# Whole-row weight conversion, the gelu product on VectorE, six gate tiles and earlier first loads in an eight-core backbone block

**Trace summary.** The page is one execution under the profiler, slowest core; times in us unless marked ns, Lnnn a source line. Parts: engine busy times, 40 slices in busy tenths (PEclk is TensorE's granted clock), DMA queues, the critical chain, the costliest instruction groups (busy, mean ns, idle before and its releaser), DMA issues. The chain is left out here.

```text
span 2780.9 us, 37324 instructions; the slowest of 8 cores (2726.2 to 2780.9 us)
## 1 busy us (share of the span) xinstructions
PE 2370.3 (85%) x11736; PEld 1094.0 (39%) x11736; DVE 1368.2 (49%) x1785; ACT 1127.5 (41%) x1919; POOL 720.2 (26%) x577
## 2 busy tenths in 40 slices
PE   0784598899988854999969999998998999999896
PEld 0441333334433321455424444443443444444342
DVE  0774757887888782777712222221333222222143
ACT  0775867776777770445522222221112222222011
POOL 0000024422334210222333333331123333333022
PEclk9896899988899986999979999999999999999998
DMA  9436298999956438888633434344973434343684
GB/s 171 137 122 178 65 175 130 130 118 147 136 114 108 94 65 260 270 260 255 223 105 91 105 94 106 93 104 113 311 261 90 106 93 107 91 104 90 198 267 146
DMA packets 283342, 405.62 MB, mean 146 GB/s; under 512 B 72176, under 2 KB 204144, under 8 KB 283024
## 3 DMA queue, kind: packets, MB, share of 16 engines
q1 hardware_dynamic: 182448, 297.25, 37.7%
q0 software_dynamic: 99600, 102.85, 22.0%
q10 hardware_dynamic: 1104, 3.15, 0.4%
HBM read 285.23 MB, written 114.96 MB: 144 GB/s over the span
## 5 line engine op out<-in xcount | busy, mean ns | idle before, releaser
L1522 PE MATMUL ps<-H,rgn 128*128 128x512 bf16 (+1 forms) x3520 | 650.1, 345 | 62.5 <-ACT U L1586 26.7
L1687 POOL TENSOR_TENSOR DG<-I,FCQ 128x2048 bf16<-128x2048 bf16 x88 | 316.8, 3621 | 663.0 <-PE ps L1539 656.8
L1522 PEld LDWEIGHTS ps<-H,rgn 128*128 128x128 bf16 x3520 | 301.1, 98 | 420.9 <-issue 93.1
L1627 DVE CAST U<-ps 128x512 bf16<-128x512 f32 (+1 forms) x220 | 125.9, 597 | 550.7 <-PE ps L1522 310.1
L1586 ACT ACTIVATE U<-ps 128x512 bf16<-128x512 f32 (+1 forms) x220 | 109.9, 524 | 585.2 <-PE ps L1522 309.0
L1539 PE MATMUL ps<-UT,DG 128*128 128x512 bf16 x1408 | 324.8, 388 | 12.7 <-DMA UT<-U 12.4
L1668 DVE SCALAR_TENSOR_TENSOR P<-ps,FBQ,GTG 128x512 bf16<-128x512 f32 x176 | 132.0, 751 | 221.0 <-PE ps L1539 215.8
L1539 PEld LDWEIGHTS ps<-UT,DG 128*128 128x128 bf16 x1408 | 134.2, 98 | 183.1 <-issue 20.0
L1614 ACT ACTIVATE GTG<-ps,FBQ 128x512 f32<-128x512 f32 x176 | 120.9, 687 | 191.0 <-DVE P L1668 137.5
L1560 PE MATMUL ps<-rgn,PB 128*128 128x512 bf16 x704 | 157.8, 386 | 9.1 <-DMA rgn<-wd_s 9.1
L1560 PE MATMUL ps<-wdh,PB 128*128 128x512 bf16 x704 | 153.9, 379 | 0.0
(11 more groups left out here) (174 smaller groups left out, 3360.5 us busy)
## 6 DMA issues: line engine op xcount, KB each, us to landing
UT<-U SPq DMA_DIRECT2D x704, 70.1 KB, 2.1
gate_s<-GR SPq DMA_DIRECT2D x128, 256.0 KB, 8.8
GG<-gate_s SPq DMA_DIRECT2D x64, 512.0 KB, 6.0
rgn<-wu_s SPq DMA_DIRECT2D x44, 512.0 KB, 4.4
PB<-P SPq DMA_DIRECT2D x704, 32.0 KB, 1.9
rgn<-wd_s SPq DMA_DIRECT2D x40, 512.0 KB, 6.4
wdh<-wd_s SPq DMA_DIRECT2D x40, 512.0 KB, 6.2
XA<-x SPq DMA_DIRECT2D x8, 2048.0 KB, 10.3
```

The costliest lines, as they stand in the source:

```text
L1522: ins = e.matmul(o, lhsT=w[:, kc, (c % 2) * 128:(c % 2) * 128 + 128], rhs=rhs, start=kc == 0, stop=kc == 7)
L1627: return e.tensor_copy(out=dst, in_=src)
L1687: e.tensor_tensor(out=DG[d % 3][:], in0=I32[:].unsqueeze(1).broadcast_to([128, 64, 32]), in1=FCQ[:, 2 * (s % 22) + wi, :].unsqueeze(2).bro ...
```

**Timings so far.**

| what | value |
|---|---|
| runs | 2766.84, 2770.18 and 3039.99 us; median 2770.18 |
| profiled execution, its own time | 2782.41 us |
| span of its slowest core (core 6) | 2780.9 us |
| spans of all cores | 2726.2 to 2780.9 us |
| mean granted TensorE clock, die 0 and die 1 | 0.954 and 0.948 of full speed |
| busy share of the span | TensorE 85%, VectorE 49%, ScalarE 41%, GpSimd 26% |
| mean busy share of the DMA engines, 430 to 580 us | 1.02 |
| the same, 580 to 730 us | 0.97 |
| the same, 730 to 880 us | 0.65 |
| the same, 880 to 1000 us | 0.53 |
| VectorE busy in those four stretches | 120.59, 124.24, 124.69 of 150 us, 98.18 of 120 us |
| TensorE busy and granted clock there | 126.82 (0.94), 148.09 (0.82), 133.62 (0.95), 100.08 (0.96) |
| wu_s<-w_up, the converting DMA, 22 of 512 KB | median 22.4 us from issue to landing |
| gate_s<-GR, 128 of 256 KB | median 8.8 us |
| rgn<-wu_s, 44 of 512 KB | median 4.4 us |
| the chain of work that ended last | SyncE's queue 27% of the span (UT<-U 15%, PB<-P 12%), TensorE 16% |

**Computes.**

```python
h_lat = modulate(x, norm1_g, sh1, sc1)
z_f, z_x, z_y, z_g = split_in(h_lat @ w_in)          # Fourier | RG-LRU x | gelu branch | merge gates
hf, hb = lru_scans(z_x, ...)                         # two scans over 4096 positions, 8 heads of 128 channels
f = fourier_mix(z_f) @ w_f
r = ((hf + hb) * gelu(z_y)) @ w_r                    # the gelu product
g_f, g_r = split(sigmoid(z_g), 2)
x = x + g1 * ((g_f * f + g_r * r) @ w_o)             # merge
u = dwconv2d(modulate(x, norm2_g, sh2, sc2) @ w_up)  # ConvFFN, 2 * D_FF columns
gate, val = split(u, 2)
x = x + g2 * ((gelu(gate) * val) @ w_down)
out = rms_norm(x, final_g)
```

**Change tried.** The converted copies of w_f, w_r and w_up are laid out with whole rows of the source, so that a converting DMA moves rows of 1024 or 2816 columns instead of 256; the ConvFFN's panels are then read from that copy in pieces of 256 columns. The product with gelu(y) moves from GpSimd to VectorE. GR has six tiles instead of four (the two more lie over G1ROW's space). In the last head the order of the gate and gelu matmuls differs. In the last LRU window, WF, YB[0] and WR are loaded over input blocks that are no longer needed; before the merge stage ends, four ConvFFN panels are loaded into space below H2. In the merge stage, the first matmul that reads WR waits for all four parts of it.

```diff
-    wf_s = nc.dram_tensor("wf_s", [4, 128, 1024], BF16, kind="Internal").ap()
-    wr_s = nc.dram_tensor("wr_s", [4, 128, 2048], BF16, kind="Internal").ap()
+    wf_s = nc.dram_tensor("wf_s", [128, 4, 1024], BF16, kind="Internal").ap()
+    wr_s = nc.dram_tensor("wr_s", [128, 8, 1024], BF16, kind="Internal").ap()
     wo_s = nc.dram_tensor("wo_s", [4, 128, 2048], BF16, kind="Internal").ap()
-    wu_s = nc.dram_tensor("wu_s", [22, 128, 2048], BF16, kind="Internal").ap()
+    wu_s = nc.dram_tensor("wu_s", [128, 8, 2 * DFF], BF16, kind="Internal").ap()
...
+    GR += [Alloc(g_off + 2048 * i)(f"GR{4 + i}", [128, 512], F32) for i in range(2)]
...
-    wf_v = wf_d.rearrange("(kc p) (m c) -> m p kc c", p=128, c=256)
-    wr_v = wr_d.rearrange("(kc p) (m c) -> m p kc c", p=128, c=256)
+    wf_v = wf_d.rearrange("(kc p) c -> p kc c", p=128)
+    wr_v = wr_d.rearrange("(kc p) c -> p kc c", p=128)
     wo_v = wo_d.rearrange("(q kc p) n -> q p kc n", p=128, kc=2)
-    wu_v = wu_d.rearrange("(kc p) (m c) -> m p kc c", p=128, c=256)
+    wu_v = wu_d.rearrange("(kc p) c -> p kc c", p=128)
...
+    need("wf_in wr_in0 wr_in1 wr_in2 wr_in3 yb0 w0 w1 w2 w3")
+    al = Alloc(DYN)
+    WR = al("WR", [128, 8, 1024], BF16)
+    WF = al("WF", [128, 4, 1024], BF16)
+    YB = [al(f"YB{i}", [128, 4, 512], BF16) for i in range(2)]
+    merge_end = al.off
+    RG = [Alloc(DYN + 16384 + 4096 * i)(f"rgn{i}", [128, 2048], BF16) for i in range(4)]
...
     BESIDE = ("cv cv gf gr gf gr cv cv gf gr gf", "zx gf zx gr zx gr zx gf gr", "md zx gr zx zx zx zy zy zy zy", "cv cv gf gr gf cv cv zy zy zy zy")
+    LAST_BESIDE = ("cv cv gf gr gf gr cv cv gf gr gf gr", "gf gr gf gr gf gr gf gr", "md zy zy zy zy", "zy zy zy zy")
...
-        plan(w, BESIDE[w % 4])
+        plan(w, BESIDE[w % 4] if w < 28 else LAST_BESIDE[w % 4])
...
-            q.wait_ge(f"gst{n % 4}", 16 * (n // 4))
-            e.activation(out=GR[n % 4][:], in_=ps[4 + u % 4][:], func=AF.Tanh, scale=0.5).then_inc(*inc("l_eva"))
+            q.wait_ge(f"gst{n % 6}", 16 * (n // 6))
+            e.activation(out=GR[n % 6][:], in_=ps[4 + u % 4][:], func=AF.Tanh, scale=0.5).then_inc(*inc("l_eva"))
...
             e.tensor_tensor(out=LH1[:, t0:t0 + TH], in0=LH1[:, t0:t0 + TH], in1=LHB[:], op=ALU.add).then_inc(*inc("l_hs"))
+            evicted(q, "zy", h, 2 * oi + 1)
+            q.wait_ge("l_hs", 4 * h + oi + 1)
+            e.tensor_tensor(out=GTL[:, t0:t0 + TH], in0=GTL[:, t0:t0 + TH], in1=LH1[:, t0:t0 + TH], op=ALU.mult).then_inc(*inc("l_ro"))
...
-        def product(h, oi):
-            hf = quarters(dirs(h)[1])[oi]
-            t0 = hf * TH
-            evicted(q, "zy", h, 2 * oi + 1)
-            q.wait_ge("l_hs", 4 * h + oi + 1)
-            e.tensor_tensor(out=GTL[:, t0:t0 + TH], in0=GTL[:, t0:t0 + TH], in1=LH1[:, t0:t0 + TH], op=ALU.mult).then_inc(*inc("l_ro"))
...
-            n -= 12
-            if n < -8:
-                e.dma_start(out=wf_s[n + 12].rearrange("p (kc c) -> p kc c", c=256), in_=wf_v[n + 12]).then_inc(*inc("cv_w3", 16))
-            elif n < -4:
-                e.dma_start(out=wr_s[n + 8].rearrange("p (kc c) -> p kc c", c=256), in_=wr_v[n + 8]).then_inc(*inc("cv_w3", 16))
-            elif n < 0:
-                e.dma_start(out=wo_s[n + 4].rearrange("p (kc c) -> p kc c", c=1024), in_=wo_v[n + 4]).then_inc(*inc("cv_w3", 16))
-            elif n < 22:
-                e.dma_start(out=wu_s[n].rearrange("p (kc c) -> p kc c", c=256), in_=wu_v[n]).then_inc(*inc("cv_wu", 16))
-            elif n < 44:
-                hc, m = (n - 22) // 11, (n - 22) % 11
+            if n < 2:
+                e.dma_start(out=wf_s[:, 2 * n:2 * n + 2, :], in_=wf_v[:, 2 * n:2 * n + 2, :]).then_inc(*inc("cv_w3", 16))
+            elif n < 6:
+                k = 2 * (n - 2)
+                e.dma_start(out=wr_s[:, k:k + 2, :], in_=wr_v[:, k:k + 2, :]).then_inc(*inc("cv_w3", 16))
+            elif n < 10:
+                e.dma_start(out=wo_s[n - 6].rearrange("p (kc c) -> p kc c", c=1024), in_=wo_v[n - 6]).then_inc(*inc("cv_w3", 16))
+            elif n < 26:
+                kc, cs = (n - 10) // 2, slice((n - 10) % 2 * DFF, (n - 10) % 2 * DFF + DFF)
+                e.dma_start(out=wu_s[:, kc, cs], in_=wu_v[:, kc, cs]).then_inc(*inc("cv_wu", 16))
+            elif n < 48:
+                hc, m = (n - 26) // 11, (n - 26) % 11
                 e.dma_start(out=wd_s[hc][:, 2 * m:2 * m + 2, :], in_=wd_v[hc][:, 2 * m:2 * m + 2, :]).then_inc(*inc("cv_wd", 16))
...
+            if w == 31:
+                computed(q, "gf", 7, 7)
+                computed(q, "gr", 7, 7)
+                computed(q, "zy", 7, 3)
+                q.wait_ge("cv_w3", 160)
+                q.wait_ge("y_st", 64)
+                e.dma_start(out=WF[:], in_=wf_s).then_inc(*inc("wf_in", 16))
+                e.dma_start(out=YB[0][:], in_=y_s[0]).then_inc(*inc("yb0", 16))
+                for m in range(4):
+                    e.dma_start(out=WR[:, 2 * m:2 * m + 2, :], in_=wr_s[:, 2 * m:2 * m + 2, :]).then_inc(*inc(f"wr_in{m}", 16))
...
-    al = Alloc(DYN)
+    al = Alloc(merge_end)
...
-        q.wait_ge("cv_w3", 192)
-        rows_y(0)
...
+        q.wait_ge("b_mm", 2 * NSTEP)
+        q.wait_ge("cv_wu", 256)
+        for i in range(4):
+            e.dma_start(out=RG[i][:].rearrange("p (kc c) -> p kc c", c=256), in_=wu_s[:, :, (i % 2 * 11 + i // 2) * 256:(i % 2 * 11 + i // 2 + 1) * 256]).then_inc(*inc(f"w{i}", 16))
...
-                q.wait_ge(f"wr_in{m // 2}", 16)
+                for i in range(4):
+                    q.wait_ge(f"wr_in{i}", 16)
...
-        e.dma_start(out=WF[:].rearrange("p m kc c -> p m (kc c)"), in_=wf_s.rearrange("m p f -> p m f")).then_inc(*inc("wf_in", 16))
-        for m in range(4):
-            e.dma_start(out=WR[:, m].rearrange("p kc c -> p (kc c)"), in_=wr_s[m]).then_inc(*inc(f"wr_in{m}", 16))
...
-                q.wait_ge("cv_wu", 352)
-            e.dma_start(out=RG[slot][:], in_=wu_s[wi * 11 + cp]).then_inc(*inc(f"w{slot}", 16))
+                q.wait_ge("cv_wu", 256)
+            e.dma_start(out=WUP[slot], in_=wu_s[:, :, (wi * 11 + cp) * 256:(wi * 11 + cp + 1) * 256]).then_inc(*inc(f"w{slot}", 16))
...
-                up_panel(half, 0, wi)
+                if half == 1:
+                    up_panel(half, 0, wi)
...
-                        up_panel(half, c // 2 + 1, wi)
+                        if half == 1 or c > 1:
+                            up_panel(half, c // 2 + 1, wi)
```

More of the change, by code:

```diff
@@ L707, in build_program @@
          "zf_st0 zf_st1 zf_st2 c_u c_ub c_gmm c_tanh c_exp c_sq c_b c_bu c_h c_h0")
-    need("y_st row_st l_gc gst0 gst1 gst2 gst3 rst0 rst1 rst2 rst3 "
+    need("wf_in wr_in0 wr_in1 wr_in2 wr_in3 yb0 w0 w1 w2 w3")
[5 more added lines that the diff above has]
+    RG = [Alloc(DYN + 16384 + 4096 * i)(f"rgn{i}", [128, 2048], BF16) for i in range(4)]
+    need("y_st row_st l_gc gst0 gst1 gst2 gst3 gst4 gst5 rst0 rst1 rst2 rst3 "
          "l_dg l_unit l_eva l_evd l_ub l_gmm l_tanh l_exp l_aa l_sq l_b l_bu l_h l_car l_hs l_ro")
@@ L1080, in pool_l @@
                         cast(h, pos)
-                    if h > 0:
-                        product(h - 1, pos)
             if p == 1 and h + 1 < 8:
@@ L1088, in pool_l @@
                         cast(h + 1, pos)
-                    product(h, pos)
             convert(2 * w)
@@ L1113, in sp_l @@
                     evicted(q, kind, head, k)
-                    e.dma_start(out=gate_s[k, head][:, 0 if kind == "gf" else 1, :], in_=GR[n % 4][:]).then_inc(*inc(f"gst{n % 4}", 16))
+                    e.dma_start(out=gate_s[k, head][:, 0 if kind == "gf" else 1, :], in_=GR[n % 6][:]).then_inc(*inc(f"gst{n % 6}", 16))
             if p == 0 and h > 0:
@@ L1126, in sp_l @@
         result(7, 3)
+        for i in range(6):
+            q.wait_ge(f"gst{i}", 16 * len(range(i, 128, 6)))
         for i in range(4):
-            q.wait_ge(f"gst{i}", 16 * 32)
             q.wait_ge(f"rst{i}", 16 * 8)
@@ L1132, in build_program @@
     stage(pe_l, act_l, dve_l, pool_l, sp_l)
-    over("y_st row_st l_gc gst0 gst1 gst2 gst3 rst0 rst1 rst2 rst3 "
+    over("y_st row_st l_gc gst0 gst1 gst2 gst3 gst4 gst5 rst0 rst1 rst2 rst3 "
          "l_dg l_unit l_eva l_evd l_ub l_gmm l_tanh l_exp l_aa l_sq l_b l_bu l_h l_car l_hs l_ro")
-    need("rows_in wf_in wr_in0 wr_in1 wr_in2 wr_in3 wo_in yb0 yb1 rb0 rb1 gg0 gg1 gg2 gg3 xq0 xq1 xq2 xq3 xq4 xq5 "
+    need("rows_in wo_in yb1 rb0 rb1 gg0 gg1 gg2 gg3 xq0 xq1 xq2 xq3 xq4 xq5 "
          "b_mm b_gt b_mg b_omm b_og b_x1 b_sum b_rms b_rcp b_xs b_tr b_ev")
-    al = Alloc(DYN)
+    al = Alloc(merge_end)
     H2 = al("H2", [128, 8, 2112], BF16)
     h2_end = al.off
-    WF = al("WF", [128, 4, 4, 256], BF16)
-    WR = al("WR", [128, 4, 8, 256], BF16)
     WO = al("WO", [128, 8, 1024], BF16)
-    YB = [al(f"YB{i}", [128, 4, 512], BF16) for i in range(2)]
     RB = [al(f"RB{i}", [128, 8, 512], BF16) for i in range(2)]
@@ L1209, in pe_b @@
             if t < NSTEP:
```

(19 more changed lines are left out.)

**Outcome.** New time over old: 0.9875, so faster.

The changed kernel took 0.9875 of the time before, with a 95% interval of 0.9833 to 0.9917: about 2732 us against about 2766. Its undisturbed runs were 2728.76 and 2735.92 us; four more, of 2892.61 to 3029.11 us, ran with one die at a lower clock, and the ratio leaves such runs out on both sides. The profiled execution took 2735.92 us, with a span of 2734.4 us on its slowest core, core 4.

What follows compares the result with a forecast made beforehand. In the LRU stage no engine was full; VectorE, about 82% busy, and its exchange with ScalarE set the pace. Terms 20 + 5 + 1 + 10 + 3 - 3 = 36 us gave 2734 us, 2702 to 2764 eight times in ten.

Steps and rivals of the forecast that it cites:

- Gate stores: LRU stage: whole rows and two more tiles remove most of ScalarE's 60.0 us wait for gate stores; 20 us counted.
- The product: LRU stage: 39 us of new VectorE operations against 49 us back from faster L942 products; 5 of the 10 us counted.
- The first boundary: Merge boundary: RB's load took 21 us, sharing engines with WF, YB and WR, against a median of 11.0; 10 us counted.
- GpSimd's last product: GpSimd's last product, moved to VectorE with the others: 1 us counted as gain.
- The ConvFFN's start: ConvFFN's first matmul waited for panels issued at 1415.1 and began at 1418.5; 3 us counted as gain.
- The smaller panel pieces: ConvFFN panels in 512-byte pieces, issued some 15 us before use; 3 us charged, at the second half's restart.
- The strongest way to a slower kernel: Smaller pieces hold up U to UT copies behind SyncE's queue: 88 us more, 2822 us; slower by over 2%: chance 0.04.

**Why the prediction was right on the time and wrong on the sources.**

The forecast was 2734 us within 2702 to 2764; the measured ratio, 0.9875 of about 2766 us, gives 2732. The main cause of the outcome is the move of the gelu product from GpSimd to VectorE: made alone on the kernel before, it brought the LRU stage from 675.1 to 653.5 us, where the whole change has it at 653.1, and undone alone in the changed kernel it put the stage back to 672.6. The mean of the cores' spans, over the runs that the ratios use, was 2747.3 us before, 2727.7 with the product moved alone, and 2734.9 with all of the change but the product. The changed kernel stood at 2715.3, in two runs of another series, and between series the kernel before differed by up to 4 us. So the product is worth about 20 of some 32 us to the average core. By the slowest core, which is the metric, the move alone gains 14 us and its undoing costs 25. The rest is the earlier loads, about 16 us at two stage boundaries, less 7 us that the ConvFFN lost.

- **Gate stores, 20 us forecast from whole rows and two more tiles: wrong.** The step assumed that whole rows lighten the DMA engines and that a third of ScalarE's wait of 60.0 us reaches the stage. The share of the DMA engines stayed at about 1.0 while weights were converted, and with long written rows single gate stores took up to 38.9 us to land, against 14.3 before. With four tiles the changed kernel took 1.005 of the time before. The six tiles make that good. Whole rows, tiles and the new order of the last head together, beyond the product's move, changed the stage by 0.4 us. Nor did the wait weigh so much: in the kernel before, cores 1, 3 and 5 waited 13.5 to 18.9 us for gate stores and took 669.4 to 673.7 us for the stage, cores 0, 2 and 4 waited 44.7 to 47.2 us and took 673.7 to 676.6. And the 60.0 us, as VectorE's 61.5 us for square roots, were read on core 6, slowed by a clock of 0.81; the median of the cores waited 45.8 us.
- **The product, 5 us forecast: far too small.** The removal of the contention was sized well: VectorE's multiplication of LI by LU (line 942), of which 30 of 64 took longer, up to 3.0 us, now takes 1.226 us each time, and its sum fell by 47 us, from 125.6 to 78.4 in the median of the cores, against 49 forecast. The new work on VectorE was near the 39 us forecast: 1.40 us each, 45 us for 32. VectorE's busy time in the LRU stage hardly changed, 578.4 and 573.0 us. The step that failed is the one from there to the stage: the gain was taken from the difference of the two sums, and halved. What fell was VectorE's waiting for ScalarE's square roots, in the median of the cores from 57.5 to 40.2 us; it was 38.3 with the product moved alone on the kernel before, and 57.7 with it put back in the changed kernel. On core 1, where gate stores play almost no part, the stage takes 667.0 us with the product on GpSimd and 651.0 without. That a pause in the middle of the exchange (the multiplication stands ahead of the scan) costs more than the same time after the scan is a reading, and was not tested apart.
- **The granted clock, with no term in the forecast: its part is open.** In the medians of the cores, the granted clock of the LRU stage rose from 0.955 to 0.970; it was 0.968 with the product moved alone and 0.958 with it put back. An estimate from these: 0.015 of a stage of 653 us is up to 10 us of TensorE's time. No run tells whether the clock only followed the shorter waits or gave part of the gain.
- **The first boundary, 10 us forecast for the load of RB and 1 for GpSimd's last product: measured 12.8.** RB's transfer (the first block of LRU rows) no longer shares the engines with WF, YB and WR. With the product on GpSimd in both, the boundary fell from 24.9 to 13.6 us, which goes to the early loads. The product moved alone took 2.4 us off it, of which 0.9 is the shorter last product and the rest is less than the cores of one kernel differ.
- **The ConvFFN's start, 3 us forecast: measured 3.2.** Its first matmul no longer waits for a panel.
- **The smaller panel pieces, 3 us charged: the mechanism was another, and the size 7.** The loss is not at the restart of the second half, where the charge was put: the stretch between the turns of the two halves took 255.8 us before and 255.5 after. Each pair of cut-up panels takes 0.3 us longer from its issue to the next copy on SyncE's queue, and the turns lengthen by as much: 20 turns make 6 us. With panels contiguous again the ConvFFN went from 1359.6 to 1351.9 us, and to 1354.3 with whole rows read but panels written. The strongest way to a slower kernel named this queue, but priced it by the panel's landing time, 4.4 us for each of 20 turns, where the 0.3 us of its issue is what counts.
- **The errors cancelled, and that the time came out is luck.** 26 us were forecast for the LRU stage (gate stores, the product and GpSimd's last product) and 22.0 came; the boundaries gave 3 us more than forecast, the ConvFFN took 4 more, and 3.5 came in the merge stage, for which nothing was forecast and no run gives a cause.

The pattern of the contention, in the timeline of core 1 of the kernel before:

```profile
749.96 1.22 DVE L938 SCALAR_TENSOR_TENSOR LI<-LI,LR 128x1024 f32<-128x1024 f32 x1
749.99 0.72 ACT L852 ACTIVATE LR<-ps,gab 128x512 f32<-128x512 f32 x1
750.19 2.98 POOL L1026 TENSOR_TENSOR GTL<-GTL,LH 128x1024 bf16<-128x1024 bf16 x1 [4.37 <-ACT GR L871]
750.56 0.72 ACT L854 ACTIVATE LI<-ps,gxb 128x512 f32<-128x512 f32 x1
751.28 2.98 DVE L942 TENSOR_TENSOR LI<-LI,LU 128x1024 f32<-128x1024 f32 x1
```

and of core 1 of the changed kernel:

```profile
735.06 1.23 DVE L994 TENSOR_TENSOR GTL<-GTL,LH 128x1024 bf16<-128x1024 bf16 x1
...
736.20 1.22 DVE L948 SCALAR_TENSOR_TENSOR LI<-LI,LR 128x1024 f32<-128x1024 f32 x1
...
737.52 1.23 DVE L952 TENSOR_TENSOR LI<-LI,LU 128x1024 f32<-128x1024 f32 x1
```

GpSimd's product runs from 750.19 to 753.17. VectorE's product starts at 751.28 and ends at 754.26, 1.09 us after GpSimd's end, not much less than its whole undisturbed time: it does next to nothing until GpSimd is done. The same holds the other way. GpSimd's product starts while VectorE's instruction of line 938, which reads two tiles, is running, and ends 1.99 us after that one's end at 751.18; the last product of the stage, which meets no such instruction, took 2.13 us. The Trainium skill, page "SBUF — State Buffer", section "SBUF: two separate sides", says just that: the two engines share a pair of ports which whoever starts first holds for its whole instruction, and a VectorE instruction with two SBUF inputs takes part when the GpSimd instruction reads SBUF. The trace agrees, 2.98 us against 1.226.

Not all of this contention is gone. GpSimd still casts the convolved input, and VectorE's sum of the two scans often meets a cast. On core 4 of the changed kernel (shortest, median and longest, in ns):

```profile
L991 DVE TENSOR_TENSOR LH<-LH,LHB x32: 1209/1995/2062, 419.2 to 1009.8; 128x1024 f32<-128x1024 f32 x32
...
L1032 POOL CAST LUB<-LU x32: 1032/1840/1992, 352.7 to 937.8; 128x1024 bf16<-128x1024 f32 x32
```

20 of the 32 sums ran beside a cast and took 2.02 us, the others 1.22. That is 16 us of VectorE's time which neither kernel saves; what it costs the stage was not tried.

**What to carry to other kernels.**

Before counting an operation on GpSimd as free, look at what runs on VectorE beside it: if the two-operand instructions of VectorE have two durations, as 1.226 and 2.98 us here, the difference is the price, and it can lie on the chain of work that sets the time while GpSimd's instruction does not. A change of a copy's layout has to be costed at both ends: here long rows written by one queue held up small stores of another, and the reader that had to cut them up paid on the queue that issues. A wait read on one core is to be compared with the same core, since the stage took from 669 to 692 us on the cores of one execution here, as much as the change gave. Where a total comes out as forecast, undo the parts one by one before believing the terms.

**What the runs showed of the hardware that was not expected.**

- Long written rows held up small stores of another queue. With w_up written in rows of 2816 columns of 2 bytes, single stores of 256 KB took up to 38.9 us to land on core 4; with the same source rows written in pieces of 512 bytes, up to 18.6 us; with column blocks, up to 17.9 us. The mean share of the DMA engines from 430 to 670 us was 0.99 to 1.08, 1.15 to 1.27 and 0.99 to 1.02 in the three, so the landing times do not follow it. The Trainium skill, page "DMA: Bandwidth & Descriptors", section "Queues, rings and completion order", has each DMA engine take turns between queues packet by packet; longer pieces would make longer turns, which fits these numbers, but no run here shows the turns themselves.
- The issue of a DMA on SyncE's queue took longer for 512 KB in pieces of 512 bytes than for the same in contiguous panels: a pair took 1.29 us against 0.99.
- Taking GpSimd's product away shortened the median landing of the gate stores, issued by SyncE, from 7.2 to 4.9 us on core 4, and on every other core. The transfers are the same, but GpSimd issues its own at other moments, and those landed sooner too (w_up's conversions 16.5 us in the median on core 4, against 21.3). The cause was not tried. With short written pieces and the product on VectorE the median was 7.7 us, without harm to the stage.
